# Moving LayerNorm scaling, a sample's transposes and a gating product within the queues of a hybrid decoder layer

## The chip, the cores and the metric

The kernel runs on all 8 cores of one Trainium2 chip. Each core computes the same program on its own prompt sequence of 2048 positions and on 16 of the 128 sample rows; no core talks to another. The metric is the device time in microseconds of the slowest core, as a median of runs: 515.81 us before (three runs, 515.62 to 516.26). What is timed is each whole execution of the one program, from the first to the last instruction and a little around them.

## The reference, cut to what matters

One layer, and then a final RMSNorm. All of it is computed for prompts (2048 positions) and for samples (one position with 30 stored rows).

```python
h = _rmsnorm(x, norm_g)
z = h @ w_in                                   # 1024 -> 6144
a_val, a_gl, a_gate, b_u, b_v, b_gate = split(z)
a_in = a_val * sigmoid(a_gl)
a_conv = depthwise_conv_31(concat([conv_buf, a_in])) + conv_b
a_out = silu(_layernorm(a_conv, a_ln_g, a_ln_b)) * silu(a_gate)
vn = _layernorm(b_v, b_ln_g, b_ln_b)
gated = tril(w_s) @ vn (per chunk of 128 positions and per head) + b_s
b_out = b_u * gated * silu(b_gate)
y = rmsnorm(x + concat([a_out, b_out]) @ w_out, final_g)
```

## The kernel before

Every engine has its queue written out by hand: the functions `tensor`, `scalar` (ACT), `vector` (DVE), `gpsimd` (POOL) and `sync` (SP) issue instructions in program order, and an engine that waits for a semaphore holds everything behind it in its queue. Matrix products go to four PSUM tiles of 2 KB by 2 per partition, which the class `Pairs` hands out strictly in turn: `take` makes TensorE wait until the tile's previous user has been read, so every fourth product waits for the reader of the product four places earlier.

The stages on TensorE are, in order:

- Gate stage (about 10 to 83 us). The normalised input tiles are transposed (`x_transposes`, with `x_transposes_sample` for the 16 sample rows), ACT and DVE copy them out as `xT` (`x_out`, `x_out_sample`), and `gate(s, p)` multiplies four column blocks s by seven parts p of the positions. ACT's `gate` takes the silu of each result. `gate(0, 6)` is the first product that reads the sample's columns of `xT`.
- Convolution (84 to 249 us): `conv_in` and `conv`, with ACT's tanh and DVE's products. DVE's `conv_out` leaves the convolution in `Y`, 16 slices f of 1024 values per partition.
- `v_tile` (213 to 275 us) for the second branch, with DVE's statistics.
- Heads (275 to 395 us). For each head h of 8 there are five products `head_in(h, b)`, the blocks b = 0 to 4 of 512, 512, 512, 264 and 264 positions, and two `spatial(h, j)`, one ahead of b = 0 and one ahead of b = 2 (for head 0 behind b = 0 and b = 2). In the order of the tiles: in(h,0) in(h,1) spatial(h,1) in(h,2) in(h,3) in(h,4) spatial(h+1,0) in(h+1,0) and so on. For each block ACT takes the silu of its gate half (`head_gate`, into one of two buffers), DVE multiplies it by the other half (`head_u`, which frees the product's tile), computes `tm` from the spatial product (DVE's `spatial`, in pairs, which free that tile) and multiplies the two (`head_mix`).
- Output projection (395 to 504 us), and a short tail.

The LayerNorm of the convolution is spread into the queues of the head stage. After `v_tile`, DVE computes the scale's input (`conv_norm_scale`), POOL raises it to -1/2, and DVE's `conv_norm_shift` forms the bias. Then 16 instructions `conv_norm(f)` scale the slices: DVE does f = 0 to 7, ACT f = 8 to 15, in pairs behind chosen blocks. SP waits for all 16 (`dve_nrm` 8 and `act_nrm` 8) and then issues 16 DMA transposes, `transpose_conv_out(i)`, two for each of 8 chunks c of 128 channels. ACT's `ln_silu` (two instructions per chunk) waits for its chunk's two transposes (`d_yt`) and stands in ACT's queue behind the block that the table `CHUNKS` gives: chunk 0 behind `head_gate(1, 3)`, ahead of `head_gate(1, 4)`. DVE's `mix_a` multiplies the result into `mixA`, at the same block. `ln_silu` writes `sl`, which lies over `tS`, so the first also waits until DVE has added the sample's taps (`sample_last_tap`, `dve_lt` 2). POOL loads weights of later heads into `ring` when a head is through (`load_slot`; that for slot 1 when `head_in(1, 4)` is done).

Of the kernel before, what the change touches and what calls it, by code (L numbers as in the profile page):

```python
# [53 lines left out]

CHUNKS = {(1, 3): 0, (2, 2): 1, (3, 0): 2, (3, 3): 3, (4, 2): 4, (5, 0): 5, (5, 3): 6, (6, 2): 7}

PARTS = [(0, 256, 0, 2), (256, 256, 2, 2), (512, 256, 4, 2), (768, 256, 6, 2), (1024, 512, 8, 4), (1536, 512, 12, 4),
# [15 lines left out]
def bf16_of(tile):  # L75

    return tile[:].bitcast(BF16)
# [7 lines left out]
def build_program():  # L85
# [30 lines left out]
    with es:  # L116
# [217 lines left out]
        def _(pe):  # L334
# [6 lines left out]
            def x_transposes(p):  # L341
                col, n, t0, nt = PARTS[p]
                if nt == 2:
                    bk = bf16_of(pairs.take(pe, ("xt", p, 0), act_xt, p + 1, dve_xt, p + 1))
                    halves = [bk[:, 0:1024], bk[:, 1024:2048]]
                else:
                    halves = [bf16_of(pairs.take(pe, ("xt", p, 0), act_xt, p + 1)),
                              bf16_of(pairs.take(pe, ("xt", p, 1), dve_xt, p + 1))]
                if p == 0:
                    pe.wait_ge(pool_c, 2)  # L350
                for i in range(nt):
                    t = t0 + i
                    pe.wait_ge(dve_xh, t + 1)
                    for k in range(8):
                        c = (k % 4) * n + i * 128
                        ins = pe.transpose(out=halves[k // 4][:, c:c + 128], in_=xh[:, t % 4, k * 128:(k + 1) * 128],  # L356
                                           identity=ident[:])
                    ins.then_inc(pe_xt, 1)

            def x_transposes_sample():  # L360
                bk = bf16_of(pairs.take(pe, "xts", act_xt, 7))
                pe.wait_ge(dve_xh, 17)
                for k in range(8):
                    ins = pe.transpose(out=bk[:, k * 16:k * 16 + NS], in_=xh[0:NS, 0, k * 128:(k + 1) * 128],
                                       identity=ident[0:NS, 0:NS])
                ins.then_inc(pe_xt, 1)

            def feature_major(bk, s, col, n):

                for j in range(2):  # L370
                    for k in range(8):
                        ins = pe.matmul(out=bk[:, j * 512:j * 512 + n], lhsT=ring[:, s, k, j * 128:(j + 1) * 128],  # L372
                                        rhs=xT[:, k, col:col + n], start=(k == 0), stop=(k == 7))
                return ins

            def gate(s, p):
                i = G_ORDER.index((s, p))
                bk = pairs.take(pe, ("g", s, p), act_sg, i + 1)
                if p == 0:
                    pe.wait_ge(dve_wc, s + 1)  # L380
                if s == 0:
                    pe.wait_ge(act_xt, p + 1)
                    if p < 6:
                        pe.wait_ge(dve_xt, p + 1)
                feature_major(bk, s, G_COLS[p][0], G_COLS[p][1]).then_inc(pe_g, 1)
# [185 lines left out]
            gate(1, 4)  # L571
            x_transposes(5)
            gate(2, 4)
            gate(3, 4)
            x_transposes_sample()
            for s in range(4):
                gate(s, 5)
                gate(s, 6)
# [30 lines left out]
        def _(act):  # L609
# [19 lines left out]
            def x_out_sample():  # L629
                act.wait_ge(pe_xt, 17)  # L630
                bk = bf16_of(pairs.of["xts"])
                for k in range(8):
                    ins = act.activation(out=xT[:, k, SEQ:NTOK], in_=bk[:, k * 16:k * 16 + NS], func=AF.Copy,  # L633
                                         scale=ng[:, k:k + 1])
                ins.then_inc(act_xt, 1)

            def gate(s, p):
                col, n = G_COLS[p]
                act.wait_ge(pe_g, G_ORDER.index((s, p)) + 1)
                act.activation(out=mixA[:, 2 * s:2 * s + 2, col:col + n],  # L640
                               in_=pairs.of["g", s, p][:].rearrange("p (a b) -> p a b", a=2)[:, :, 0:n],
                               func=AF.Silu).then_inc(act_sg, 1)
# [61 lines left out]
            def conv_norm(f):  # L704
                if f == 8:
                    act.wait_ge(dve_ln, 2)
                act.activation(out=Y[:, :, f, :], in_=Y[:, :, f, :], func=AF.Identity, scale=lr[:, f:f + 1],  # L707
                               bias=lnb[:, f:f + 1]).then_inc(act_nrm, 1)
# [13 lines left out]
            def ln_silu_sample():  # L722
                act.wait_ge(dve_slf, 2)
                act.activation(out=slS[:], in_=slf[:], func=AF.Silu).then_inc(act_lns, 1)
# [70 lines left out]
            gate(1, 4)  # L795
            x_out(5)
            gate(2, 4)
            gate(3, 4)
            x_out_sample()
            for s in range(4):  # L800
                gate(s, 5)
                gate(s, 6)
# [11 lines left out]
            for h in range(8):  # L814
                for b in range(4):
                    head_gate(h, b)
                    if h == 0 and b:
                        conv_norm(6 + 2 * b)
                        conv_norm(7 + 2 * b)
                    if (h, b) in CHUNKS:  # L820
                        ln_silu(2 * CHUNKS[h, b])
                        ln_silu(2 * CHUNKS[h, b] + 1)
                    if h == 6 and b == 0:
                        ln_silu_sample()
                head_gate(h, 4)
                if h == 0:
                    conv_norm(14)
                    conv_norm(15)
            for n in range(16):
                y_square(n)  # L830
            y_square_last()
# [5 lines left out]
        def _(dve):  # L837
# [127 lines left out]
            def conv_norm(f):  # L965
                dve.tensor_scalar(out=Y[:, :, f, :], in0=Y[:, :, f, :], scalar1=lr[:, f:f + 1], scalar2=lnb[:, f:f + 1],
                                  op0=ALU.mult, op1=ALU.add).then_inc(dve_nrm, 1)
# [57 lines left out]
            def sample_last_tap():  # L1025
                dve.wait_ge(d_w30, 16)
                dve.wait_ge(d_as, 64)
                dve.tensor_tensor(out=w30B[:], in0=w30B[:], in1=aS[:], op=ALU.mult).then_inc(dve_lt, 1)
                dve.wait_ge(dve_lt, 1)
                dve.wait_ge(d_ts, 64)  # L1030
                dve.tensor_tensor(out=w30B[:], in0=w30B[:], in1=tS[:], op=ALU.add).then_inc(dve_lt, 1)
# [26 lines left out]
            def mix_a(c):  # L1058
                m = mixA[:, c, 0:SEQ].rearrange("p (b f) -> p b f", f=PH)
                for half in range(2):  # L1060
                    i = 2 * c + half
                    dve.wait_ge(act_ln, i + 1)
                    dve.tensor_tensor(out=m[:, :, 8 * half:8 * half + 8],
                                      in0=sl[:, half, :].rearrange("p (b f) -> p b f", f=8),
                                      in1=m[:, :, 8 * half:8 * half + 8], op=ALU.mult).then_inc(dve_ma, 1)
# [132 lines left out]
            for h in range(8):  # L1198
                for b in range(4):
                    if h == 0:  # L1200
                        head_u(h, b)
                    if b % 2 == 0:
                        spatial(h, b)
                        spatial(h, b + 1)
                    if h:
                        head_u(h, b)
                    head_mix(h, b)
                    if h == 0 and b:
                        if b == 1:
                            conv_norm_shift()  # L1210
                        for f in range(2 * b - 2, 2 * b):
                            conv_norm(f)
                    if h == 1 and b == 0:
                        conv_norm(6)
                        conv_norm(7)
                        sample_last_tap()
                    if h == 2 and b == 1:
                        sample_norm_scale()
                    if h == 3 and b == 1:
                        sample_norm()  # L1220
                    if h == 5 and b == 1:
                        sample_affine()
                    if (h, b) in CHUNKS:
                        mix_a(CHUNKS[h, b])
                head_u(h, 4)
                head_mix(h, 4)
                if h == 6:
                    dve.wait_ge(act_lns, 1)
                    dve.tensor_tensor(out=mixA[:, :, SEQ:NTOK], in0=slS[:], in1=mixA[:, :, SEQ:NTOK],
                                      op=ALU.mult).then_inc(dve_mas, 1)  # L1230
# [345 lines left out]
```

## Time and profile before

| | |
|---|---|
| median of 3 runs | 515.81 us |
| the profiled execution, its own time | 515.83 us |
| span of its slowest core (core 2), first to last instruction | 514.3 us |
| spans of the 8 cores | 512.0 to 514.3 us |
| TensorE busy with matmuls | 499.5 us, 97% of the span |
| DVE busy | 299.4 us, 58% |
| ACT busy | 177.0 us, 34% |
| POOL busy | 89.0 us, 17% |
| granted TensorE clock, all cores | 0.996 to 0.998 |

Times below are from the start of the span of the slowest core. A row of the timeline gives the start, the length, the engine, the line of the kernel, the operation with what it writes and reads, how many it merges and, in brackets, how long the engine was idle just before it and what ended that. Recorded lengths of neighbours overlap by some tens of nanoseconds, so what an operation takes of its engine is better read from start to start. A few matmul records are missing from a trace, for instance the first of 32 in a row that says x31.

### The profile page before, as it was taken

Reading aid. Unit: us, or ns where it says so; the run is one execution under the profiler, and the core shown is the slowest. Engines: PE = TensorE matmul, PEld = TensorE weight load, DVE = VectorE, ACT = ScalarE, POOL = GpSimd, SP = SyncE. Lnnn points to the kernel's source line nnn. Section 1 sums busy time; section 2 is a strip of 40 time slices with the busy share of each in tenths; the row PEclk is TensorE's granted clock in tenths of the full one; section 3 lists DMA queues with packets and bytes.
Section 4 is the critical chain, followed back from the end, with each engine's and each line's share of the span. In section 5 each row is a group of like instructions: output and inputs, shape, how many; then the busy total and the mean of one; then the engine's idle time right before and its main releaser. Section 6 shows DMA issues by size and latency. Waiting matters only on the chain.

```text
span 514.3 us, 9188 instructions; the slowest of 8 cores (512.0 to 514.3 us)
## 1 busy us (share of the span) xinstructions
PE 499.5 (97%) x3309; PEld 300.6 (58%) x3339; DVE 299.4 (58%) x629; ACT 177.0 (34%) x257; POOL 89.0 (17%) x122
## 2 busy tenths in 40 slices
PE   7999999999999999999999999999999999999994
PEld 3679577666767767655544566555555444444443
DVE  1545336224585699867589788766765343334534
ACT  2768642111111111144234754547451111111112
POOL 2113111017054071031123100021000000000000
PEclk9999999999999999999999999999999999999999
DMA  7997958807244172350010679988422643334532
GB/s 205 332 330 220 209 154 126 186 19 138 47 84 84 32 112 56 73 94 13 1 52 11 119 103 133 157 117 148 76 35 65 196 149 138 142 114 164 190 143 83
DMA packets 49808, 62.39 MB, mean 121 GB/s; under 512 B 36059, under 2 KB 36619, under 8 KB 49219
## 3 DMA queue, kind: packets, MB, share of 16 engines
q1 hardware_dynamic: 43843, 45.30, 32.7%
q0 software_dynamic: 5632, 16.25, 20.1%
q8 instruction: 27, 0.44, 0.4%
q10 hardware_dynamic: 288, 0.24, 0.1%
q14 instruction: 18, 0.15, 0.1%
HBM read 60.16 MB, written 11.13 MB: 139 GB/s over the span
## 4 chain that ended last, share of the span: by engine, by line
PE 90%; DMA 4%; issue 2%; DVE 1%; ACT 1%; SPq 1%; POOLq 0%; DVEq 0%; ACTq 0%
PE pp L372 29%; PE pp L417 22%; PE pp L527 20%; PE pp L457 11%; PE pp L431 4%; DMA s_wst<-w_in 4%; PE pp L481 1%; PE pp L356 1%; SPq L1369 1%; PE pp L539 1%; PE pp L410 0%; PE pp L510 0%; ACT s_xT L633 0%; ACT s_Y L707 0%; DVE s_ring L848 0%
## 5 line engine op out<-in xcount | busy, mean ns | idle before, releaser
L372 PE MATMUL pp<-s_xT,s_ring 128*128 128x512 bf16 (+2 forms) x1071 | 170.6, 317 | 4.1 <-DVE s_xT L858 1.0
L372 PEld LDWEIGHTS pp<-s_xT,s_ring 128*128 128x128 bf16 x1088 | 105.0, 98 | 63.3 <-issue 4.9
L417 PE MATMUL pp<-s_ring,s_xT 128*128 128x512 bf16 x384 | 85.0, 380 | 0.0
L417 PEld LDWEIGHTS pp<-s_ring,s_xT 128*128 128x128 bf16 x384 | 54.5, 145 | 25.9
L527 PE MATMUL pp<-s_WO,s_mixA 128*128 128x512 bf16 x232 | 56.0, 379 | 0.5 <-issue 0.2
L651 ACT ACTIVATE s_th<-pp 128x512 f32<-128x512 f32 x32 | 19.1, 598 | 108.2 <-PE pp L417 108.2
L527 PE MATMUL pp<-s_WO,s_mixB 128*128 128x512 bf16 x238 | 56.3, 380 | 0.1
L879 DVE SCALAR_TENSOR_TENSOR s_X<-s_th,pp 128x256 bf16<-128x256 f32 x64 | 24.0, 415 | 48.1 <-ACT s_th L651 48.1
L750 ACT ACTIVATE s_yjunk<-s_yb 128x1024 bf16<-128x1024 f32 (+1 forms) x16 | 16.9, 1057 | 89.6 <-DVE s_yb L1075 89.6
L893 DVE TENSOR_SCALAR s_T<-s_Wl,s_M 128x384 bf16<-128x384 bf16 x128 | 41.9, 400 | 0.0
L1269 POOL TENSOR_SCALAR s_rowsf<-s_X 32x2048 f32<-32x2048 bf16 x6 | 32.3, 5376 | 47.6 <-DVE s_aS L874 47.3
L527 PEld LDWEIGHTS pp<-s_WO,s_mixB 128*128 128x128 bf16 x240 | 23.5, 98 | 28.3
L527 PEld LDWEIGHTS pp<-s_WO,s_mixA 128*128 128x128 bf16 x240 | 23.4, 98 | 28.1 <-issue 0.2
L701 ACT ACTIVATE s_sgb<-pp 128x512 f32<-128x512 f32 (+1 forms) x40 | 20.0, 509 | 51.1 <-PE pp L372 47.2
L1075 DVE TENSOR_TENSOR s_yb<-pp,s_yb 128x1024 f32<-128x1024 f32 x15 | 18.3, 1223 | 30.9 <-PE pp L527 30.9
L690 ACT ACTIVATE s_vhat<-pp,s_smv 128x1024 bf16<-128x1024 f32 x16 | 19.1, 1203 | 37.9 <-POOL s_smv L1337 37.9
L457 PE MATMUL pp<-s_ring,s_xT 128*128 128x512 bf16 x128 | 30.3, 380 | 0.0
L457 PE MATMUL pp<-s_vW,s_xT 128*128 128x512 bf16 x128 | 30.2, 379 | 0.0
L1243 POOL TENSOR_TENSOR s_smy<-s_smy,s_mhalf 128x1 f32<-128x1 f32 (+1 forms) x17 | 9.3, 548 | 117.8 <-DVE s_smy L1121 113.1
L977 DVE TENSOR_TENSOR s_ug<-pp,s_sgb 128x512 f32<-128x512 f32 (+1 forms) x40 | 23.2, 581 | 9.8 <-ACT s_sgb L701 9.6
L417 PE MATMUL pp<-s_vW,s_xT 128*128 128x512 bf16 x128 | 27.8, 380 | 0.0
L925 DVE BATCH_NORM_STATS2 s_smv<-pp 128x6 f32<-128x512 f32 x32 | 20.6, 686 | 11.9 <-PE pp L457 11.9
(136 smaller groups left out, 511.1 us busy)
## 6 DMA issues: line engine op xcount, KB each, us to landing
s_xf<-x SPq DMA_DIRECT2D x16, 512.0 KB, 15.9
s_ring<-w_in POOLq DMA_DIRECT2D x16, 512.0 KB, 7.4
s_yb<-x SPq DMA_DIRECT2D x16, 512.0 KB, 4.4
y<-s_yb SPq DMA_DIRECT2D x15, 512.0 KB, 2.9
s_wst<-w_in SPq DMA_DIRECT2D x4, 1024.0 KB, 17.8
s_WO<-w_out POOLq DMA_DIRECT2D x8, 512.0 KB, 8.9
s_vW<-w_in POOLq DMA_DIRECT2D x4, 512.0 KB, 10.8
s_st<-st SPq DMA_DIRECT2D x4, 480.0 KB, 12.3
```

The source lines that it names most:

```text
L372: ins = pe.matmul(out=bk[:, j * 512:j * 512 + n], lhsT=ring[:, s, k, j * 128:(j + 1) * 128], rhs=xT[:, k, col:col + n], start=(k == 0), st ...
L417: ins = pe.matmul(out=bk[:, j * 512:(j + 1) * 512], lhsT=xT[:, k, 2 * u + j:SEQ:PH], rhs=w, start=(k == 0), stop=(k == 7))
L431: ins = pe.matmul(out=bk[:, g * 128:(g + 1) * 128].rearrange("p (c f) -> p c f", f=PH)[:, :, 0:n], lhsT=XT[:, c2 % 2, 8 * q + g, 16 - d:16 ...
L457: ins = pe.matmul(out=bk[0:P, half * 512:(half + 1) * 512], lhsT=xT[:, k, col:col + P], rhs=w, start=(k == 0), stop=(k == 7))
L527: ins = pe.matmul(out=bk[0:P, half * 512:(half + 1) * 512], lhsT=m[:, k % 8, col:col + P], rhs=WO[:, k, half * 512:(half + 1) * 512], star ...
L651: act.activation(out=th[:, n % 2, :, :], in_=bk[:].rearrange("p (a b) -> p a b", a=2)[:, :, 0:256], func=AF.Tanh, scale=0.5).then_inc(act_ ...
L701: act.activation(out=sgb[:, n % 2, 0:cols], in_=pairs.of["b", h, b][:, 0:cols], func=AF.Silu).then_inc(act_gb, 1)
L879: dve.scalar_tensor_tensor(out=X[:, c2 % 2, :, p * 8:(p + 1) * 8], in0=th[:, n % 2, j, :].rearrange("p (g c) -> p g c", c=8), scalar=1.0, ...
L893: ins = dve.tensor_scalar(out=T[:, i % 2, :, c, :], in0=Wl[:, c2 % 2, q * n:(q + 1) * n].rearrange("p (g l) -> p g l", l=LAGS), scalar1=M8 ...
L925: dve.bn_stats(out=vbn[0:P, t, 6 * half:6 * half + 6], in_=v[0:P, half * 512:(half + 1) * 512]).then_inc(dve_bn, 1)
L977: dve.tensor_tensor(out=ug[:, n % 2, 0:cols], in0=pairs.of["b", h, b][:, 512:512 + cols], in1=sgb[:, n % 2, 0:cols], op=ALU.mult).then_inc ...
L1269: pool.tensor_scalar(out=rowsf[96:128, :, :].rearrange("q p (g c) -> q g p c", c=8), in0=X[96:128, c2 % 2, 16 * j:16 * j + 16, :].rearrang ...
```

## The change

Nothing is added to or taken from what is computed. Four things move in the queues:

- `x_transposes_sample` on TensorE and `x_out_sample` on ACT go one place up, ahead of `gate(3, 4)`.
- ACT's `conv_norm` 8 to 15 move one block later: behind blocks 2, 3 and 4 of head 0 and block 0 of head 1. DVE's `conv_norm_shift` and `conv_norm` 0 to 3 move from blocks 1 and 2 to 2 and 3 of head 0, 4 and 5 from block 3 of head 0 to block 0 of head 1, 6 and 7 from block 0 to block 1 of head 1.
- The sample's last tap: its product goes up to block 1 of head 0, its addition (now `sample_add_taps`) down to block 2 of head 1.
- DVE's `mix_a` of a chunk goes one block behind ACT's `ln_silu` of it; ACT's places (`CHUNKS`) stay.

```diff
+MIXES = {(h + b // 3, (b + 1) % 4): c for (h, b), c in CHUNKS.items()}
@@ tensor
             gate(2, 4)
+            x_transposes_sample()
             gate(3, 4)
-            x_transposes_sample()
@@ scalar
             gate(2, 4)
+            x_out_sample()
             gate(3, 4)
-            x_out_sample()
...
-                    if h == 0 and b:
-                        conv_norm(6 + 2 * b)
-                        conv_norm(7 + 2 * b)
+                    if h == 0 and b >= 2:
+                        conv_norm(4 + 2 * b)
+                        conv_norm(5 + 2 * b)
+                    if h == 1 and b == 0:
+                        conv_norm(14)
+                        conv_norm(15)
...
                 head_gate(h, 4)
                 if h == 0:
-                    conv_norm(14)
-                    conv_norm(15)
+                    conv_norm(12)
+                    conv_norm(13)
@@ vector
                 dve.tensor_tensor(out=w30B[:], in0=w30B[:], in1=aS[:], op=ALU.mult).then_inc(dve_lt, 1)
+
+            def sample_add_taps():
                 dve.wait_ge(dve_lt, 1)
...
-                    if h == 0 and b:
-                        if b == 1:
+                    if h == 0 and b >= 2:
+                        if b == 2:
                             conv_norm_shift()
-                        for f in range(2 * b - 2, 2 * b):
-                            conv_norm(f)
-                    if h == 1 and b == 0:
-                        conv_norm(6)
-                        conv_norm(7)
+                        conv_norm(2 * b - 4)
+                        conv_norm(2 * b - 3)
+                    if h == 1 and b < 2:
+                        conv_norm(4 + 2 * b)
+                        conv_norm(5 + 2 * b)
+                    if h == 0 and b == 1:
                         sample_last_tap()
+                    if h == 1 and b == 2:
+                        sample_add_taps()
...
-                    if (h, b) in CHUNKS:
-                        mix_a(CHUNKS[h, b])
+                    if (h, b) in MIXES:
+                        mix_a(MIXES[h, b])
```

## Rows read from the trace of the kernel before

**Rows 1.** Timeline of PE, 46 to 86 us.
```profile
68.08 1.98 PE L372 MATMUL pp<-s_xT,s_ring 128*128 128x264 bf16 x16
70.44 12.76 PE L372 MATMUL pp<-s_xT,s_ring 128*128 128x264 bf16 x112 [0.39 <-ACT s_xT L633]
```
**Rows 2.** Timeline of ACT, 52 to 86 us.
```profile
67.95 1.02 ACT L640 ACTIVATE s_mixA<-pp 128x1024 bf16<-128x1024 f32 x1 [2.43 <-PE pp L372]
68.87 1.42 ACT L633 ACTIVATE s_xT<-pp,s_vec 128x16 bf16<-128x16 bf16 x8
```
**Rows 3.** Timeline of DVE, 52 to 86 us.
```profile
62.64 0.73 DVE L843 TENSOR_SCALAR s_xh<-s_xf,s_smx 16x1024 bf16<-16x1024 f32 x1
```
**Rows 4.** Timeline of PE, 260 to 345 us.
```profile
285.60 0.61 PE L481 MATMUL pp<-s_wsT,s_vhat 128*128 128x128 bf16 x8
...
289.65 0.61 PE L481 MATMUL pp<-s_wsT,s_vhat 128*128 128x128 bf16 x8
291.18 6.85 PE L372 MATMUL pp<-s_xT,s_ring 128*128 128x512 bf16 x31 [0.92 <-DVE s_tm L989]
...
313.17 7.22 PE L372 MATMUL pp<-s_xT,s_ring 128*128 128x512 bf16 x47
320.22 0.61 PE L481 MATMUL pp<-s_wsT,s_vhat 128*128 128x128 bf16 x8
320.67 7.07 PE L372 MATMUL pp<-s_xT,s_ring 128*128 128x512 bf16 x31
```
**Rows 5.** Timeline of ACT, 260 to 345 us.
```profile
282.46 0.60 ACT L701 ACTIVATE s_sgb<-pp 128x512 f32<-128x512 f32 x1 [1.21 <-PE pp L372]
285.67 2.37 ACT L707 ACTIVATE s_Y<-s_Y,s_sml 128x1024 bf16<-128x1024 bf16 x2 [2.61 <-DVE s_sml L961]
287.95 0.57 ACT L701 ACTIVATE s_sgb<-pp 128x512 f32<-128x512 f32 x1
...
295.76 0.58 ACT L701 ACTIVATE s_sgb<-pp 128x512 f32<-128x512 f32 x1
...
304.17 4.25 ACT L718 ACTIVATE s_sl<-s_yt,s_vec 128x1024 bf16<-128x1024 bf16 x2
308.31 0.38 ACT L701 ACTIVATE s_sgb<-pp 128x264 f32<-128x264 f32 x1
```
**Rows 6.** Timeline of DVE, 260 to 345 us.
```profile
285.41 0.17 DVE L961 SCALAR_TENSOR_TENSOR s_sml<-s_sml 128x16 f32<-128x16 f32 x1
...
291.22 1.00 DVE L966 TENSOR_SCALAR s_Y<-s_Y,s_sml 128x1024 bf16<-128x1024 bf16 x2
...
297.99 1.00 DVE L966 TENSOR_SCALAR s_Y<-s_Y,s_sml 128x1024 bf16<-128x1024 bf16 x2
...
308.52 0.69 DVE L1063 TENSOR_TENSOR s_mixA<-s_sl,s_mixA 128x1024 bf16<-128x1024 bf16 x1 [1.23 <-ACT s_sl L718]
309.13 0.42 DVE L977 TENSOR_TENSOR s_ug<-pp,s_sgb 128x264 f32<-128x264 f32 x1
...
310.14 1.40 DVE L989 SCALAR_TENSOR_TENSOR s_tm<-pp,s_vec,s_Cm 128x512 f32<-128x512 f32 x2
...
313.80 0.69 DVE L977 TENSOR_TENSOR s_ug<-pp,s_sgb 128x512 f32<-128x512 f32 x1 [0.79 <-ACT s_sgb L701]
...
318.45 0.68 DVE L977 TENSOR_TENSOR s_ug<-pp,s_sgb 128x512 f32<-128x512 f32 x1
```
**Rows 7.** Line L1393, SP's first two transposes: issue ns, first and last start; landing.
```profile
L1393 SPq DMA_TRANSPOSE s_yt<-s_Y x2: 1304/1310/1317, 299.1 to 300.5; - x2
DMA to landing us min/median/max: 3.3/3.4/3.4
```
**Rows 8.** The same landing time, for the second transpose alone on core 1.
```profile
DMA to landing us min/median/max: 4.9/4.9/4.9
```
**Rows 9.** The same landing time, for the 12 transposes into Y on core 2.
```profile
DMA to landing us min/median/max: 3.3/4.3/11.5
```
**Rows 10.** Timeline of POOL, 270 to 400 us: the load of ring slot 1.
```profile
306.07 0.53 POOL L1246 DMA_DIRECT2D s_ring<-w_in  x1 [15.13 <-PE pp L372]
```

## The prediction

> **What bounds the kernel now.** I read four views. The page says that TensorE is busy for 499.5 of 514.3 us at a granted clock of 0.998, and the chain that ended last is 90% PE, so no other engine's total matters. What can move is TensorE's idle time, and the table of its waits lists it: apart from the start-up it holds two short waits in mid-kernel, one of 0.9 us for DVE's `tm` in the head stage [rows 4] and one of 0.4 us for ACT's copy of the sample's columns [rows 1]. Third, the timeline around each shows who was late. Fourth, in the timeline of PE from 298 to 395 us no row has idle time ahead of it. So a wait that arises there is paid in full, since TensorE has no slack behind it to make it good.
>
> Idle time is better taken from start to start. At the gate stage, 16 matmuls of 264 columns start at 68.08 and the next group at 70.44, where 112 of them fill 12.76 us, 0.11 each, 1.80 for 16 [rows 1]. The stall is 2.36 - 1.80 = 0.56 us. In the head stage the 8 spatial matmuls take 0.45 where the next product follows at once (320.22 to 320.67), so behind those at 289.65 `head_in(1,0)` was due at 290.10. It starts at 291.18 with its first record missing; a matmul of 512 columns takes 0.216 (3.45 for 16, below), so in truth at 290.97. The stall is 0.87 us [rows 4].
>
> **The change, part by part.**
>
> *Sample's transposes one unit up.* ACT's eight small copies, 1.42 us, end at 70.29, just ahead of TensorE's restart [rows 1, 2]. In the new place they follow the silu before, in the 2.43 us in which ACT now idles ahead of 67.95 [rows 2]. Their input is on DVE's side ready at 63.37 [rows 3], before TensorE gets to them at about 64.4. TensorE issues the same matmuls. The stall goes and nothing else is late there: -0.56 us (between -0.56 and 0, taken whole, because the copies would end near 67, almost 3 us ahead of their reader).
>
> *ACT's and DVE's norms one block later.* The old stall: ACT's norms 8 and 9 sit ahead of `head_gate(0,2)`, which so starts at 287.95, with DVE and then `tm` behind it [rows 5, 6]. In the new order that gate starts when its product is through. Large blocks take 3.45 us (320.22 - 313.17 = 7.05, less two small ones; 289.65 - 285.60 - 0.45 = 3.60 for two small ones) [rows 4], so it starts at 282.46 + 3.45 = 285.91 [rows 5]. `tm` is then ready by about 289, ahead of 290.10, and the stall of 0.87 us goes.
>
> But the norms now end later, and SP's first transpose waits for all 16. Step by step, on core 2's clock:
> - From a head's gate to the end of its mixing on DVE, 287.95 to 291.22, took 3.27 us [rows 5, 6]. So the shift runs at 285.91 + 3.27 = 289.18, and ACT's norms start 0.26 later (285.41 to 285.67), at 289.44.
> - ACT's eight norms and three gates between took 285.67 to 295.76, 10.09 us [rows 5]. The new order has the same mix, eight norms and gates of one large and two small blocks. `head_gate(1,1)` starts at 299.53.
> - DVE's last two norms stand behind the mixing of that block: gate to norms took 295.76 to 297.99, 2.23 us, the norms 1.00 and SP 0.13 more until its issue at 299.12 [rows 5 to 7]. The first transpose goes out at 302.9, 3.8 us later than before, the second 1.35 later, at 304.25.
> - With the 3.4 us that the second took to land [rows 7], ACT's first `ln_silu` starts at about 307.7. Before, it started at 304.17, straight behind its gate [rows 5]. TensorE is meanwhile 0.87 us earlier. The other wait of that silu, for the added taps, ends near 306.9, before it: behind its last norm, at 302.8, DVE has a pair of `tm`, a product, a mixing and the addition, about 4 us by neighbouring rows of the timeline.
>
> *What stands behind that silu.* In ACT's queue it is `head_gate(1,4)`, 4.14 us later (304.17 to 308.31) [rows 5]. DVE's product of that block follows 0.38 + 0.17 later, the pair of `tm` of head 2 1.01 after it (309.13 to 310.14), takes 1.40, and TensorE starts 0.27 behind it, as at 290.97 [rows 4 to 6]. With s for the silu's start, `head_in(2,2)` can start at s + 7.37. Tiles go round by four: `spatial(2,1)` needs the tile of `head_in(1,4)`, and `head_in(2,2)` that of `spatial(2,0)`. It was at 313.17 [rows 4] and is due at 312.30 without the old stall. With s = 307.75 it starts at 315.12, so TensorE stalls for 2.82 us. The point from which it costs anything is s = 304.93.
>
> *The chunk's mixing one block later.* It takes DVE's wait of 1.23 us for the second silu away [rows 6], as at each of the eight chunks. DVE's waits hold up nothing today, as PE is gapless there: 0 us of its own. Behind the new stall DVE is the late engine, though, and chunk 0's two products now lie on its path: from 310.14 to 318.45 is 8.31 us, less 0.79 idle, plus 1.22 for two products at 0.61 is 8.74 from one `tm` pair to the third block's product [rows 6]. TensorE's blocks between them take 7.05. Two further small waits follow, of 0.37 and 0.15 us by the same reckoning: +0.5 us (0 to 0.6).
>
> *The tap's halves.* The product, 1.2 us on DVE, stands from 285.4 to 286.6 and is done when the gate of block 2 arrives (285.91 + 0.60 + 0.17 = 286.7): 0. The half moved down counts in the step that ends near 306.9, also 0.
>
> *The unknown term, how long the second transpose takes to land.* Everything above slides one for one with it. The lower end is 3.3 to 3.4 us [rows 7]. The upper is 11.5, seen on a transpose at 305.6 issued just ahead of POOL's load of a ring slot at 306.07 [rows 9, 10]. That load is triggered by `head_in(1,4)` and now goes out near 305.2, about 1 us behind the second transpose, where it used to be 5.6 behind. Core 1 took 4.9 without a load beside it [rows 8]. The slowest of eight cores is timed, so I take 5.0, nearest to that row: +1.6 on s. On the sharing, the Trainium skill ("DMA: Bandwidth & Descriptors", Queues, rings and completion order) says that each DMA engine goes round the queues that have work, a packet at a time. By it the second transpose is slowed for as long as the load has packets too, which gives a time between those of the two ends; if one queue were served ahead of the other, the transpose, issued first, would keep its 3.4 us and the time would be 517.7. The trace bears the page out: a transpose issued ahead of a load took 11.5 us.
>
> **Sum.** Stalls that go: 0.56 + 0.87 = 1.43 us. Stalls that come: 2.82 + 0.5 + 1.6 = 4.9 us. Net +3.5 us. The profiled execution's own time is 515.83 us (span 514.3 and 1.5 around it), 0.02 from the median. 515.8 + 3.5 = 519.3 us. With landing at 3.4 it is 517.7.
>
> **Rivals.**
> - *Forecast, late transposes hold ACT, landing 3.3 to 6.4 us:* 517.7 to 520.7. Chance 0.63.
> - *The second transpose falls fully under the ring load,* with 6.5 to 11.5 us: 520.8 to 525.8. For it stand the 11.5 us and the load's trigger moving to within 1 us; against it that only one transpose is ahead of it, and its data should be mostly through when the load's packets begin. Chance 0.17.
> - *Other side: the two stalls go and the late norms stay hidden.* Place: ACT's first silu; price 0 if it starts by 304.93, that is if the last norm ends by 300.0 in place of 302.8. Time 515.8 - 1.4 = 514.4. For it: ACT and DVE idle for long parts of the stretch. Against it: the norms stand in queue order behind gates, and the eight norms of ACT have no idle time between them to squeeze. Chance 0.07.
> - *Half of it:* the norms end 1 to 2 us sooner than I chain them and the new stall about equals the old ones: 515.3 to 516.8. It decides if the silu starts between 305.5 and 307. Chance 0.08.
> - *The moved code does not remove the gate stage's stall,* or some wait of a few tenths comes with it: +0.6 on the forecast, inside its range. Chance 0.05, slower as well.
>
> **How the numbers follow.** 0.2% is 1.03 us, about what a measurement tells from no change. Faster than 514.8: 0.07. Within: 0.08. Slower than 516.8: 0.85. The range of 8 in 10 goes from 517.1, a little below the landing of 3.4, to 521.8, which takes in the milder part of the second case.
>
> **What would show it.** Right: no idle of PE ahead of the product at about 70; none for `tm` at 290; PE waits, of 1 to 3 us each, for DVE's product of `head_in(1,4)` and for `tm` of head 2 between 311 and 318; ACT idle ahead of its first L718 group, ended by a DMA; SP's first transpose near 302.9 less 0.6. Wrong: if that silu starts within 0.5 us of its gate, or if PE stays gapless from 285 to 395, the reckoning of the queues is at fault; if it starts late but PE does not stall, that of the tiles.

## The result, and the profile after it

The changed kernel takes 523.35 us (median of 4 runs, 523.03 to 523.52) against 515.71 us before, a ratio of 1.0146 (95% interval 1.0133 to 1.0158): 7.6 us slower, where 519.3 was forecast with a range to 521.8. The direction and the place are as forecast, the size is not. Nearly all of it lies in the head stage; what is missing in the sum is told below.

The waits of PE in the changed kernel, on its slowest core (core 5, span 521.8 us): total, times, longest.

```profile
PE pp L482 <- DVE s_ug L981: 4.8, 1, 4.8
PE pp L339 <- POOL s_sel L1297: 2.2, 1, 2.2
PE pp L357 <- DVE s_xh L847: 1.4, 1, 1.4
PE pp L373 <- DVE s_xT L862: 1.4, 1, 1.4
PE pp L373 <- DVE s_tm L993: 1.0, 1, 1.0
PE pp L373 <- DVE s_ug L981: 0.2, 1, 0.2
```

The wait on ACT's copy of the sample's columns is gone. The three in the head stage are new: 4.8 us of `spatial(2,1)` for DVE's product of block (1,4), 1.0 of the next product for `tm`, and one of 0.2, in head 5, that the forecast did not have. The timeline of PE on that core, in the gate stage and in the head stage:

```profile
63.81 0.35 PE L365 MATMUL pp<-s_ident,s_xh 16*128 16x16 bf16 x8
64.10 8.13 PE L373 MATMUL pp<-s_xT,s_ring 128*128 128x512 bf16 x56
...
288.59 0.61 PE L482 MATMUL pp<-s_wsT,s_vhat 128*128 128x128 bf16 x8
289.04 7.07 PE L373 MATMUL pp<-s_xT,s_ring 128*128 128x512 bf16 x32
...
303.90 7.07 PE L373 MATMUL pp<-s_xT,s_ring 128*128 128x512 bf16 x32
315.74 1.01 PE L482 MATMUL pp<-s_wsT,s_vhat 128*128 128x128 bf16 x8 [4.76 <-DVE s_ug L981]
317.73 10.12 PE L373 MATMUL pp<-s_xT,s_ring 128*128 128x512 bf16 x48 [0.98 <-DVE s_tm L993]
327.69 0.61 PE L482 MATMUL pp<-s_wsT,s_vhat 128*128 128x128 bf16 x8
328.13 7.07 PE L373 MATMUL pp<-s_xT,s_ring 128*128 128x512 bf16 x32
```

Both old stalls of [rows 1] and [rows 4] are gone: the gate stage runs on behind the sample's transposes, and at 289.04 the product follows the spatial matmuls after 0.45 us. The new stall stands where it was forecast. What also shows is that the 48 matmuls at 317.73 take until 327.69, 9.96 us, where the same blocks took 7.05 [rows 4]. The same stretch in the windows (columns: stretch, its length, busy us and count of each engine, granted TensorE clock, DMA share, GB/s) of core 5, and then of core 7, whose stall was 0.9 us:

```profile
306.00:313.00 7.00, 4.97 (x24) 2.06 (x21) 0.43 (x1) 2.38 (x2) 0.00 (x0) 1.00 0.86 124
314.00:323.00 9.00, 6.28 (x21) 2.68 (x22) 7.23 (x13) 2.06 (x4) 0.00 (x0) 0.50 1.05 195
324.00:334.00 10.00, 10.00 (x70) 6.26 (x68) 6.40 (x13) 7.34 (x7) 0.74 (x2) 1.00 0.92 161
```

```profile
314.00:323.00 9.00, 8.80 (x62) 5.56 (x61) 7.94 (x15) 5.28 (x5) 1.14 (x2) 1.00 1.05 196
```

On core 5 the granted clock is 0.50, the level of 1.2 GHz, from 314 to 323; TensorE had been idle from 310.8, and the clock's records put the fall at 313.4. By these records seven of eight cores have such a stretch: 10.2 us on core 5, 6.8 on four, 3.4 on two, none on core 7. Before, no core had one in mid-kernel. ACT's queue, core 5:

```profile
284.86 0.60 ACT L702 ACTIVATE s_sgb<-pp 128x512 f32<-128x512 f32 x1 [2.86 <-PE pp L373]
288.42 2.37 ACT L708 ACTIVATE s_Y<-s_Y,s_sml 128x1024 bf16<-128x1024 bf16 x2 [2.96 <-DVE s_sml L965]
...
298.50 0.59 ACT L702 ACTIVATE s_sgb<-pp 128x512 f32<-128x512 f32 x1
...
301.96 0.39 ACT L702 ACTIVATE s_sgb<-pp 128x264 f32<-128x264 f32 x1 [1.20 <-PE pp L373]
310.62 4.10 ACT L719 ACTIVATE s_sl<-s_yt,s_vec 128x1024 bf16<-128x1024 bf16 x2 [8.27 <-DMA s_yt<-s_Y]
314.62 0.84 ACT L702 ACTIVATE s_sgb<-pp 128x264 f32<-128x264 f32 x2
```

From the norms' start to the gate of block (1,1) are 288.42 to 298.50, 10.08 us (10.09 in [rows 5]). Before, the first silu stood straight behind its gate [rows 5]; now it is held 8.3 us by a DMA, with the gate of block (1,4) behind it. The second transpose's landing (line L1402) on core 5 and, below, on core 7:

```profile
L1402 SPq DMA_TRANSPOSE s_yt<-s_Y x1: 1282/1282/1282, 303.2 to 303.2; - x1
DMA to landing us min/median/max: 7.2/7.2/7.2
```

```profile
L1402 SPq DMA_TRANSPOSE s_yt<-s_Y x1: 1299/1299/1299, 303.2 to 303.2; - x1
DMA to landing us min/median/max: 3.3/3.3/3.3
```

**How I account for a core.** Stages on TensorE are measured from start to start. The head stage, here from the sample's eight v transposes to the first matmul of the output projection, is nearly free of start-up noise. It took 123.8 us on seven cores before (124.15 on the eighth). Without its stall of 0.87 it would be 123.0. In the changed kernel it takes 126.4 on core 7 (landing 3.3, full clock) and 132.7 on core 5. On core 5 that is +8.8 us: -0.87 for the old stall, +3.4 for the late silu at a landing of 3.3 (126.4 - 123.0), +3.9 for the landing of 7.2 and the remaining 2.4 for the clock. The last figure is a remainder, but the rows agree with it: the three blocks at 317.73 took 2.9 us longer than at full clock, and two small waits of 0.26 us for DVE that core 7 has behind its blocks are absent on core 5. The rest of core 5's span changed by -0.9, of which 0.56 is the stall in the gate stage.

### The profile page after: what moved, and what is told of

Same layout as the page of the kernel before. It is cut to its first block, busy times and chain, and to the rows that moved or that the text cites. A ratio compares the mean times of both kernels' runs of the same rounds, so it can differ in the third digit from the quotient of the medians.

```text
span 521.8 us, 9218 instructions; the slowest of 8 cores (515.7 to 521.8 us)
## 1 busy us (share of the span) xinstructions
PE 504.2 (97%) x3339; PEld 301.5 (58%) x3339; DVE 299.5 (57%) x629; ACT 176.7 (34%) x257; POOL 91.7 (18%) x122
## 4 chain that ended last, share of the span: by engine, by line
PE 92%; DMA 2%; issue 2%; DVE 1%; ACT 1%; SPq 0%; POOLq 0%; DVEq 0%; ACTq 0%
PE pp L373 32%; PE pp L418 21%; PE pp L528 20%; PE pp L458 11%; PE pp L432 4%; DMA s_wst<-w_in 2%; PE pp L357 1%; PE pp L482 1%; ACT s_sl L719 1%; PE pp L540 1%; PE pp L339 1%; PE pp L411 0%; PE pp L511 0%; DVE s_mixA L1069 0%; DVE s_ug L981 0%
## 5 line engine op out<-in xcount | busy, mean ns | idle before, releaser
L373 PE MATMUL pp<-s_xT,s_ring 128*128 128x512 bf16 (+2 forms) x1088 | 174.9, 321 | 2.7 <-DVE s_xT L862 1.4
```

## The experiments

**The first silus one place further down ACT's queue**, everything else as changed.

```diff
-CHUNKS = {(1, 3): 0, (2, 2): 1, ...
+CHUNKS = {(2, 0): 0, (2, 2): 1, ...
```

> The changed kernel, with ACT's first pair of silus moved from behind head_gate(1,3) to behind head_gate(2,0), and its mixing to block 1 of head 2. Theory (the late transposes hold ACT's queue ahead of head_gate(1,4)): the two gates that TensorE's tiles wait for no longer stand behind the silu, which starts near 310.6 even where the second transpose lands after 7.2 us; the gate that then stands behind it, of block (2,1), is needed only some 3 us later. No stall of PE in the head stage, no stretch at half clock, and both old stalls gone: 514.4 us (0.3% under the kernel before). Rival (DVE is overloaded by the moved norms, taps and mixes, wherever the silu stands): DVE's load is the same as in the changed kernel, so stalls on tm stay and the time is 517 or more.

Measured: 518.49 us, 1.0052 of before (1.004 to 1.0064). It takes 4.9 us off the changed kernel, which confirms that the two gates behind the silu were what TensorE waited for, but it does not reach 514.4: the time lies where the rival had put it. On the four cores with a landing of 3.3 the head stage is 124.3 us, with waits of 0.6 and 0.3; on the others, with landings of 6.0 to 8.1, it is 126.3 to 128.5, and three of these four have 3.4 us at half clock. PE on core 2, landing 8.1:

```profile
316.38 1.96 PE L373 MATMUL pp<-s_xT,s_ring 128*128 128x264 bf16 x16 [0.43 <-DVE s_ug L981]
321.55 1.01 PE L482 MATMUL pp<-s_wsT,s_vhat 128*128 128x128 bf16 x8 [3.21 <-DVE s_tm L993]
```

The stall moved one spatial product on. The silu ends at 314.8 and only then comes the gate of block (2,1), behind which DVE has its product and mixing, the sample's statistics and the chunk's two products, all ahead of the next `tm` pair. So the rival had a part in it: DVE has little to spare there, though where the second transpose lands after 3.3 us it costs 0.6 us and not 3.

**Norms and taps back, the other two parts kept.**

```diff
 (the kernel before)
-            gate(3, 4)
-            x_transposes_sample()
+            x_transposes_sample()
+            gate(3, 4)
...
-                    if (h, b) in CHUNKS:
-                        mix_a(CHUNKS[h, b])
+                    if (h, b) in MIXES:
+                        mix_a(MIXES[h, b])
```

> The kernel before with the sample's transposes one unit up and the mixes one block later; the norms and the taps stay where they were. Theory: the transposes go out at 299.1 as before and nothing is late; the gate stage's stall of 0.56 us goes: 515.2 us. Rival (the later mixes put DVE behind): a wait of TensorE for tm or ug in the head stage, time above 515.8. The stall of 0.87 us on tm ahead of head_in(1,0) stays in both.

Measured: 515.63 us, 0.9998 (0.9988 to 1.0008); the whole loss is gone with the norms. The old wait for `tm` at 289 is back, 0.7 to 0.9 us on all cores, as expected. The gate stage's wait is gone, but the gain expected of it is partly spent: the head stage takes 124.14 to 124.67 instead of 123.84. The timeline of PE and of DVE on core 5 shows one new wait, in head 5:

```profile
351.98 0.35 PE L501 MATMUL pp<-s_ident,s_YS 16*128 16x16 bf16 x8
352.59 2.75 PE L374 MATMUL pp<-s_xT,s_ring 128*128 128x512 bf16 x12 [0.27 <-DVE s_ug L979]
```

```profile
350.82 1.29 DVE L1065 TENSOR_TENSOR s_mixA<-s_sl,s_mixA 128x1024 bf16<-128x1024 bf16 x2
352.02 0.43 DVE L979 TENSOR_TENSOR s_ug<-pp,s_sgb 128x264 f32<-128x264 f32 x1
```

The sample's `y_transposes_sample` in head 5 takes one tile extra, so `head_in(5,1)` comes to the tile of block (4,4) a turn early. The two products of chunk 4, moved behind block (4,3), stand ahead of DVE's `head_u(4,4)`: 0.3 us. With the mixes in the old place (ACT's norms alone, and norms and taps alone, both below) this wait is absent.

**POOL's load of ring slot 1 two blocks later.**

```diff
-            pool.wait_ge(pe_b, 10)
+            pool.wait_ge(pe_b, 12)
             load_slot(21, 1)
```

> The changed kernel, with POOL's load of ring slot 1 triggered two blocks later (when head_in(2,1) is done, near 311, in place of head_in(1,4)). If it is this load beside the second transpose that makes it land after 5.7 to 7.2 us on six cores: it lands after 3.4 everywhere, the stall on ug shrinks from up to 5.0 to about 0.9 us, as on the two cores where it landed after 3.4, and the clock drops less or not at all: 517.5 to 519. If it is the train of transposes behind it that delays it: 523.4 as before.

Measured: 518.5 us, 1.0053 (1.0038 to 1.0067), 4.9 us off. The second transpose lands after 3.3 to 3.4 us on all eight cores, and the wait on `ug` is 0.9 to 1.0 everywhere. On core 5, which took 7.2 before:

```profile
L1402 SPq DMA_TRANSPOSE s_yt<-s_Y x1: 1300/1300/1300, 302.8 to 302.8; - x1
DMA to landing us min/median/max: 3.3/3.3/3.3
```

The train of 14 transposes behind it is the same, so it is the load that delays it. The DMA queues of the changed kernel on core 5 from 306 to 308 us (packets, MB, share), q1 being SP's and q0 POOL's, then the same stretch on core 2 with the load later, whose second transpose went out within 0.2 us of the same time:

```profile
q0 software_dynamic: 13, 0.05, 58.7%
q1 hardware_dynamic: 2, 0.00, 0.1%
```

```profile
q1 hardware_dynamic: 1538, 0.38, 98.6%
```

In the changed kernel 2078 packets of SP's queue ran from 302 to 306 on core 5; the load went out at 304.15, and from 306 on SP's queue all but stops with its third and fourth transposes waiting. From 308 to 310.5 the two run side by side:

```profile
q0 software_dynamic: 74, 0.30, 74.8%
q1 hardware_dynamic: 70, 0.01, 4.7%
```

The Trainium skill ("DMA: Bandwidth & Descriptors", Queues, rings and completion order) says that a DMA engine takes turns between the queues that have work, a packet at a time. This stretch of the trace agrees, 74 packets against 70, with 4 KB each on one side and 256 or 4 bytes on the other. The 2 us ahead of it differ, 13 packets against 2.

Why the second transpose lands late behind that standstill can be read from the packets. A transpose here is 1024 packets of 256 bytes and 32 of 4 bytes. On core 5 the last data packet of the second one starts at 306.02, just ahead of the standstill, and its 4-byte packets start only from 308.45 to 310.12; it lands at 310.5. On cores 1 and 7, which landed after 3.3 to 3.4 us, the 4-byte packets start between 305.5 and 306.1, ahead of the standstill. On the six late cores they start 1.3 to 2.4 us after the last data packet. So nearly all of the data was through in time, and a last few small packets were not.

The load is not the only thing that stops SP's queue. In the kernel before, on core 2, it stood still for a microsecond although the load went out only at 306.07 [rows 10], with two transposes under way. From 304.5 to 305.5:

```profile
q1 hardware_dynamic: 18, 0.00, 4.4%
```

With the load later, three of the eight cores still have 3.4 us at half clock, with the same waits of 0.9 and 1.4 us as the five that have none; their head stage is 127.6 against 126.4 to 126.5, so such a stretch costs 1.1 us.

**TensorE kept busy in the stall.**

```diff
+                if (h, b) == (2, 1):
+                    feature_major(bk, s, U_COLS[b][0], U_COLS[b][1])
                 feature_major(bk, s, U_COLS[b][0], U_COLS[b][1]).then_inc(pe_b, 1)
```

> The changed kernel, with the product head_in(2,1), the last ahead of the long stall, done twice over, 3.45 us of TensorE work that stands inside the stall of 3.2 to 5.0 us. If the stretch at half clock behind the stall comes from TensorE's idling: it is shorter or gone, worth up to 2.9 us, and the time is 520.5 to 522 in spite of the added work. If the clock falls for another reason: the time stays at 523.4, or rises where the stall was under 3.45 us, and the half clock stays.

Measured: 522.16 us, 1.0126 (1.0113 to 1.0139), 1.2 us less than the changed kernel in spite of 3.45 us more work. PE on core 0, second transpose landed after 6.5 us:

```profile
303.68 10.52 PE L373 MATMUL pp<-s_xT,s_ring 128*128 128x512 bf16 x47
314.78 0.61 PE L484 MATMUL pp<-s_wsT,s_vhat 128*128 128x128 bf16 x8 [0.58 <-DVE s_ug L983]
316.99 7.00 PE L373 MATMUL pp<-s_xT,s_ring 128*128 128x512 bf16 x47 [1.60 <-DVE s_tm L995]
```

With the gap filled, no core but one (core 6, still 1.36 idle, 3.4 us at half clock) leaves full clock, and the next three blocks take 7.1 us instead of 9.96. Seven cores had a slow stretch without the filling. So the idling brings the half clock. The time is 0.2 us above the expected span. The 1.2 us are not the whole price of the half clock: the slowest core is core 6, which still had 3.4 us of it, and the slow matmuls of the changed kernel partly fill the waits for DVE that follow.

**ACT's norms alone one block later.**

```diff
 (the kernel before, sample's transposes one unit up; ACT only)
-                    if h == 0 and b:
-                        conv_norm(6 + 2 * b)
-                        conv_norm(7 + 2 * b)
+                    if h == 0 and b >= 2:
+                        conv_norm(4 + 2 * b)
+                        conv_norm(5 + 2 * b)
+                    if h == 1 and b == 0:
+                        conv_norm(14)
+                        conv_norm(15)
...
-                    conv_norm(14)
-                    conv_norm(15)
+                    conv_norm(12)
+                    conv_norm(13)
```

> The kernel before with the sample's transposes one unit up and only ACT's eight norms one block later; DVE's shift, norms, taps and mixes stay where they were. Theory (the old stall came from norms 8 and 9 ahead of head_gate(0,2) on ACT alone, and what made the transposes late was the shift behind block 2 on DVE): ACT's norms start at about 286.4 instead of 285.7, DVE's last norm ends no later than 299.0, the first transpose goes out at 298 to 299, no PE wait in the head stage, which takes 123.0 us in place of 123.8: time 514.4. Rival (any norm of ACT one block later makes the transposes late): first transpose after 300, a stall on ug before 315 and 517 us or more.

Measured: 514.10 us (513.87 to 514.25, 5 runs), 0.9967 (0.9955 to 0.998). It is the one version that beats the kernel before, by 1.6 us. ACT on core 5:

```profile
285.46 0.60 ACT L701 ACTIVATE s_sgb<-pp 128x512 f32<-128x512 f32 x1 [2.86 <-PE pp L372]
285.95 2.36 ACT L707 ACTIVATE s_Y<-s_Y,s_sml 128x1024 bf16<-128x1024 bf16 x2
...
296.86 0.60 ACT L701 ACTIVATE s_sgb<-pp 128x512 f32<-128x512 f32 x1 [0.60 <-PE pp L372]
```

The norms follow the gate at once, since DVE's shift, still behind block 1, is done by then; in the changed kernel ACT idles 2.96 us for it. The first transpose goes out at 295.0 to 296.8 on the eight cores, about 2 us earlier than before and 1 to 4 earlier than I expected, as DVE too is no longer held up by the late gate. The second lands after 3.3 to 3.4 us, long before the load of 303 to 305. PE has no wait in the head stage, which takes 122.97 us on every core. Three things stayed in place here against the changed kernel, DVE's shift, its norms and the taps; no run separates them. The trace of the changed kernel names the shift (ACT's 2.96 us) and DVE's last two norms, behind block (1,1), which end at 301.7 just ahead of the first transpose.

**Both cures on the changed kernel**, the silus further down and the load later.

> The changed kernel with both: first silus behind head_gate(2,0), and POOL's load of ring slot 1 two blocks later. Theory: the second transpose lands after 3.3 us on all cores, all do as the four good cores with the silu moved alone, a stall of 0.6 on tm and one of 0.3 on ug, no half clock: head stage 124.3 us, time 515.0 to 515.5. Rival (the landing varies for another reason than the load): single cores keep landings of 6 to 8 us and the time stays near 518.

Measured: 515.58 us, 1.0003 (0.9993 to 1.0012); head stage 124.3 on all eight cores, second transpose 3.3 to 3.5 us everywhere, no half clock. The stage is as expected and the rival out; what remains over 122.97 are two waits of 0.6 and 0.3 and what stands around them, so the changed order is mended to no more than where it began.

**Norms and taps alone.**

```diff
 (the changed kernel)
-            x_transposes_sample()
-            gate(3, 4)
+            gate(3, 4)
+            x_transposes_sample()
...
-                    if (h, b) in MIXES:
-                        mix_a(MIXES[h, b])
+                    if (h, b) in CHUNKS:
+                        mix_a(CHUNKS[h, b])
```

> The kernel before with norms and taps moved as in the change, but the sample's transposes and the mixes where they were. Theory: the norms alone carry the loss, 523 to 524 (the gate stage's 0.56 us is back, and the mixes' later place costs 0.3 in the head stage, which goes). Rival (the mixes one block later carry a good part of it): 520 or less.

Measured: 522.74 us, 1.0136 (1.0123 to 1.015). The norms, with the taps, carry the loss. The time is a little under the 523 to 524 expected. The wait on `ug` behind chunk 4 is absent, and so are the two small waits of 0.26 us behind the new stall.

## Why the prediction was right in place and wrong in size

Two terms failed: the landing was put 2.2 us too low, and the half clock behind the stall was not in the sum at all. With the landing alone put right, the prediction's sum would be 521.5, still inside its range; the clock's 2.4 us carried it out. The landing of 7.2 us is the second case of the rivals (6.5 to 11.5 us, 520.8 to 525.8), to which I had given 0.17. Its price had no clock in it either: for 7.2 us it gives the same 521.5.

- **The two stalls that go** (0.56 and 0.87 us): both went. Restored order without new stalls (ACT's norms alone) gives 1.6 us, against 1.43.
- **The queue that carries the delay** (shift, ACT's norms, DVE's last norms, transposes, silu, gate of block (1,4)): right link by link. On core 5 norms to gate (1,1) took 10.08 us for a predicted 10.09; `head_in(2,2)` started 7.11 after the silu for 7.37. Counted from the start of the head stage, the first transpose went out at 31.88 against 28.08 before, the 3.8 us later that were forecast.
- **The stall at a landing of 3.3 us**: forecast 2.7 + 0.5 = 3.2, measured 3.4 (core 7, and all full-clock cores with the load later), of which 0.3 belongs to the mixes below. The two small waits of 0.37 and 0.15 are two of 0.26 on core 7, and they go when the mixes go back (norms and taps alone).
- **The landing, the unknown term, was mis-sized.** I took 5.0 us from a core without a load beside it, though I had the trigger of the load within 1 us of the transpose. Measured 7.2 on the slowest core, 5.7 to 7.2 on six of eight, inside my ends of 3.3 and 11.5. With eight cores and the slowest timed, the value to take was nearer to the upper rows: 2.2 us short. "Its data should be mostly through when the load's packets begin" was true, and still did not help, because the last 4-byte packets were not.
- **A step was missing: the clock.** I costed a stall as idle time alone, and put nothing for what follows it. Behind it seven cores ran at half clock for 3.4 to 10.2 us, which cost core 5 about 2.4 us (a stretch of 3.4 us cost 1.1 with the load later). No row of before showed a stall of this length in mid-kernel, but the page of the profile did show a clock, and a stall of several us on a TensorE otherwise never idle should have had a term with a lower end of 0.
- **The mixes one block later** were put at 0 of their own. That step failed: they cost 0.3 us, at a place outside the stretch that I walked through (head 5), by a tile taken out of turn.

Together, for core 5's head stage: +4.0 forecast (3.3 + 1.6 - 0.87), +8.8 measured. Of the 4.8 between them 2.2 are the landing, 2.4 the clock, and the rest the mixes less a tenth or so. The part ahead of the head stage was 0.3 us quicker than forecast there, and the slowest core is not the same one before and after, so the medians are 4.05 apart.

## What to carry to other kernels

When work moves down one engine's queue, follow its last product, not its own cost: here a DMA issue that waited for the latest of 16 small operations held a silu, and the gate behind it held TensorE. Move only the instruction that is in the way: ACT's norms alone gave all the gain, while moving DVE's shift and norms with them delayed what both wait for. And a stall that appears on a TensorE without idle time is to be priced with a stretch at half clock behind it, on the slowest of the cores.

## What the runs showed of the hardware

- A stall of 3 to 5 us in mid-kernel brought the granted clock from 1.0 to 0.5, with stretches of 3.4, 6.8 or 10.2 us. Waits of 0.9 and 1.4 us close together did so on some cores and not on others. With the silus later, single waits of 1.7, 1.9 and 3.2 us were followed by 3.4 us at half clock and one of 2.6 us was not. Keeping TensorE at work through the wait kept the clock on seven of eight cores. What decides in the short cases is open.
- A 512 KB load from POOL's queue issued 0.9 us behind a DMA transpose of SP's made it land after 5.4 to 8.1 us in some cores and 3.2 to 3.6 in the others; with the load later, in both kernels that have it, and with ACT's norms alone, all eight take 3.3 to 3.5. A landing near 5 us does occur without this load: in the kernel before, on cores 1 and 6 (4.9 and 5.4), and with the norms back, on three cores (4.8 to 5.3), it landed before the load was even issued. What delays those is open. In three of the four profiled kernels with such a load (silus later, TensorE kept busy, norms alone) exactly the cores 1, 3, 5 and 7 had the short landing. In the changed kernel it was 1 and 7. Why is open.
- SP's queue stood nearly still for about 2 us on core 5, from 1.9 us behind the load's issue (2 packets against more than 1500 in the same time without it). It also stood for about 1 us in the kernel before, ahead of this load.
